# Expert retrieval of a two-layer decoder trunk: gathered expert rows replaced by whole expert tables streamed once a layer

## The chip, the cores and the metric

The kernel runs on one NeuronCore of a Trainium2 chip, in float32 throughout, and is written engine by engine with semaphores between the engines. The metric is the device time of one execution in microseconds, the median of three runs. The trace comes from one profiled execution. All times in it count from the first instruction of the span.

## What is computed

Two layers over 256 tokens of width 1024. Layer 0 mixes with RWKV-7 and an mLSTM, layer 1 with a gated attention of 16 heads; each is followed by a norm, an expert retrieval block and another norm. The change is in the retrieval, which the reference does for blocks of 128 tokens:

```python
q = (xb @ w_q).reshape(T, PEER_HEADS, 2, PEER_DHALF)          # 8 heads, 2 halves of 128
s1 = jnp.einsum('thd,hnd->thn', q[:, :, 0], sub_k1)           # 128 keys a half
s2 = jnp.einsum('thd,hnd->thn', q[:, :, 1], sub_k2)
v1, i1 = lax.top_k(s1, K); v2, i2 = lax.top_k(s2, K)          # K = 16
cand = (v1[..., :, None] + v2[..., None, :]).reshape(T, PEER_HEADS, K * K)
sc, ci = lax.top_k(cand, K)
eid = e1 * PEER_NKEYS + e2                                    # of 128*128 experts
gate = jax.nn.softmax(sc.astype(jnp.float32), axis=-1)
act = jax.nn.gelu(jnp.einsum('td,thkd->thk', xb, u_tab[eid]), approximate=False)
return jnp.einsum('thk,thkd->td', gate * act, v_tab[eid])
```

Each token picks 8 x 16 = 128 of 16384 experts. An expert has a row u (its hidden unit is gelu(x.u)) and a row v, both of 1024 numbers. The layers have tables of their own.

## The kernel before

Tokens are two blocks of 128 (`NB`), one token a partition. Weights come in strips of 256 columns, 1 MiB each, which SyncE loads in the order of the list `strips` into a ring of three buffers (`wring`); a load waits until the strip three places earlier is used up. `project` (L617) multiplies a strip's eight 128x128 tiles with the transposed activations `xT` and sums in a PSUM bank. The eight banks are given out in the order of `bank_plan` (L187), and TensorE, which writes them, waits in `claim` until the former holder has been taken out by ScalarE or VectorE.

VectorE chooses the experts (`route`, L1814): top 16 by pairs of max, index and replace operations, a table of 256 sums a head, top 16 again, and one-hot products for the expert numbers. GpSimd then issues one indirect DMA a slot (`gather`, L587): 128 tokens' rows of a joined table u|v, 1 MiB, into a ring of ten (`RING`) places of the arena. For each row VectorE forms the 128 dot products with the residual `xres` (`Stream.dot`, L1870), ScalarE turns them into weights by gelu and gate and spreads each into a diagonal matrix (`Weights`, L1327 to L1340), and TensorE multiplies the diagonal with the gathered v row in two matmuls of 512 columns (`Experts.row`, L996), which adds the row to the block's sum in PSUM. GpSimd reuses a place when TensorE is through with its row.

There are 4 x 128 slots (two layers, two blocks). They flow in pairs, woven by hand into the rest: while block 0 and block 1 of layer 0 run out their rows, the queries and routing of the others go on, and layer 1's input projections, attention and queries are done once a block (`mixer1`, `mixer1_tail`), with a pair of rows after each strip or attention step (`strip_pairs`, `attention_pairs` and their like say how many). So the weights of layer 1 are loaded twice.

Of the kernel before, what the change touches and what calls it, by code (L numbers as in the profile page):

```python
# [27 lines left out]
U32 = mybir.dt.uint32  # L28
ALU = mybir.AluOpType
# [3 lines left out]
P = 128  # L33
# [23 lines left out]
EH = 8  # L57
# [5 lines left out]
FIRST_PAIR, LATER = PAIRS[:1], PAIRS[1:]  # L63
FIRST_GROUPS = ((0, 1), (1, 2)) + PAIRS[1:]
RING_PLACES = (2, 3, 4, 8, 1, 5, 6, 7, 0, 9)
RING, EARLY_ROWS, MIXED_ROWS = len(RING_PLACES), 4, 8
DIAGS = 8
NPAIRS = SLOTS // 2
PE_LAG, ROW_LAG = 1, 2

def first_pairs(g, hook):

    return 0 if g == 0 else int(hook in (2, 5)) if g == 1 else 1

def later_pairs(g, hook):

    return 1

def tail_pairs(hook):

    return int(hook in (0, 1, 2, 4, 5, 6))

def routed_pairs(g, hook):

    return int((8 * g + hook) % 3 != 2)

def pairs_before_exp(g):

    return sum(routed_pairs(j, i) for j in range(g + 1) for i in range(8 if j < g else 6))

NEW_PAIRS, EARLY_PAIRS = 2, 2
RMS_PAIRS = 2
OUT_PAIRS, NORM_PAIRS = 1, 3
QUERY_PAIRS = 1  # L100

def strip_pairs(i):

    return 1

def attention_pairs(s):

    return 2 if s < STEPS else 0  # L110

def on_vector(n, s):

    return False

def row_orders():

    pe, dve = {}, {}  # L120
    for n in range(2 * NB):
        for s in range(SLOTS):
            rows = dve if on_vector(n, s) else pe
            rows[(n, s)] = len(rows)
    return pe, dve

PE_ROW, DVE_ROW = row_orders()

def rows_before(rows, n):

    return sum(1 for m, _ in rows if m < n)

def gates_before(n, h):

    groups = FIRST_GROUPS if n == 0 else PAIRS
    earlier = len(FIRST_GROUPS) + (n - 1) * GROUPS if n else 0
    return earlier + next(i for i, (h0, h1) in enumerate(groups) if h0 <= h < h1) + 1  # L140

# [26 lines left out]

def attention_plan(b):

    order = []
    for s in range(STEPS + 2):
        if s < STEPS:
            order += [("att", FH * b + 2 * s), ("att", FH * b + 2 * s + 1)]
        if 1 <= s < STEPS + 1:
            order.append(("att_turn", STEPS * b + s - 1))
        if s >= 2 and (s - 2) % 4 == 3:
            order.append(("att_out", 2 * b + (s - 2) // 4))
    return order

NORMS = [(0, 0), (0, 1), (1, 0), (2, 0), (1, 1), (2, 1), (3, 0), (3, 1)]

NORM_LOADS = [sum(NORMS[i][0] != NORMS[i - 1][0] for i in range(1, e + 1)) + 1 for e in range(len(NORMS))]

def bank_plan():  # L187
# [12 lines left out]
    plan += [("x_turn", 2), ("peer_q", 2), ("peer_s", 1), ("experts", 2)]  # L200
    for h in range(2, EH):
        plan += [("peer_q", 1)] * (h < EH - 1) + [("peer_s", 1)]
    for b in range(NB):
        plan += [("experts", 2), ("x_turn", 2), ("fox_f", 1), ("fox_qk", 4), ("fox_v", 2), ("fox_og", 2), ("fox_rms", 4)]
        plan += [(name, 1) for name, _ in attention_plan(b)]
        plan += [("o_turn", 2), ("mix_out", 2), ("x_turn", 2)] + [("peer_q", 1), ("peer_s", 1)] * GROUPS
    plan += [("experts", 2)]
# [3 lines left out]
def build(nc, T, out):  # L211
    ROWS, NROWS = parameter_rows()
    ctx = ExitStack()
    with ctx:
# [13 lines left out]
        for name, n in bank_plan():  # L228
            for _ in range(n):
# [4 lines left out]
                fills[(name, k)] = max(fills.values(), default=0) + (name != "experts")  # L234
# [5 lines left out]
        turn, shared = 0, 8  # L240
        for name, k in order:
            if name == "experts":
                shared, at = 4, 4 + k % 4
            elif name == "att_out":
                at = 3
            elif name in ("att", "att_turn"):
                at = turn % 3
                turn += 1
            else:
                at = turn % shared  # L250
                turn += 1
# [21 lines left out]
        iota16 = sb("iota16", [P, TOPK])  # L273
# [16 lines left out]
        acc = masks[:]  # L290
# [20 lines left out]

        def add_strips(w, c0, c1, name, first, per):
# [17 lines left out]
        for b in range(NB):  # L330
            strips.append((T["l1_w_in_rest"].rearrange("p (k n) -> p k n", k=KT), P, "fox_f", b))
            add_strips("l1_w_in", 0, 2 * D, "fox_qk", 4 * b, 0.5)
            add_strips("l1_w_in", 2 * D, 3 * D, "fox_v", 2 * b, 0.5)
            add_strips("l1_w_in", 3 * D, 4 * D, "fox_og", 2 * b, 0.5)
            add_strips("l1_w_out", 0, D, "mix_out", 4 + 2 * b, 0.5)
            add_strips("l1_peer_wq", 0, 2048, "peer_q", EH + 1 + 4 * b, 0.5)
# [52 lines left out]

        ring = [cut(2 * D * place, 2 * D) for place in RING_PLACES]  # L390
        behind = lambda at, n: cut(RING * 2 * D + at, n)
        sc1 = behind(0, 2048).rearrange("p (i n) -> p i n", i=16)
        keyT = behind(4096, 2048).rearrange("p (i n) -> p i n", i=16)
        qT = behind(6144, 4096).rearrange("p (i n) -> p i n", i=16)
        sc = [behind(at, 2048).rearrange("p (i n) -> p i n", i=16) for at in (10240, 2048)]
        cand = behind(12288, 512).rearrange("p (h n) -> p h n", h=2)
        scr = behind(12800, 512)
        onehot = behind(13312, 512).rearrange("p (h k j) -> p h k j", h=2, k=TOPK)
# [1662 lines left out]
```

## Time and profile before

| | us |
|---|---|
| Median of three runs (1757.52 to 1759.15) | 1757.79 |
| Span of the profiled execution | 1748.6 |
| Its own time, by the median around it | about 9.2 more than the span |
| TensorE busy | 1519.2 |
| VectorE busy | 1062.6 |
| ScalarE busy | 605.5 |
| GpSimd busy | 581.8 |

The page prints no time of the profiled execution but its span, so the 9.2 us are the median less the span. Busy times are sums over records; on TensorE a float32 matmul leaves two records, and each record's end is modelled, so groups in a row can show more busy time than the starts of the next ones leave. Starts are the safer reading, and in the chain of work the pieces are cut at them. A weight load has an engine row of its own (PEld) and runs beside the matmul.

### The profile page before, as it was taken

To read this page: it belongs to the slowest core of one execution; us is meant where nothing else is said; L and a number is where in the kernel's file an instruction comes from. 1 tells how busy PE (TensorE), PEld (TensorE's weight loads), DVE (VectorE), ACT (ScalarE), POOL (GpSimd) and SP (SyncE) were. 2 spreads that over 40 slices of the span, in tenths; PEclk is the share of its full clock that TensorE was granted. 3 is DMA by queue.
4 is the path that set the end of the run, shared out by engine and by line. 5 is a ranking of instruction groups with operands and counts; after the bars stand their busy time and mean duration, and the time that the engine had idled before them with its cause. 6 is when DMAs were issued, how large, how long until landed. Compare 5 with 4: busy or idle time off the path is not lost.

```text
span 1748.6 us, 18660 instructions
## 1 busy us (share of the span) xinstructions
PE 1519.2 (87%) x6028; PEld 906.1 (52%) x6028; DVE 1062.6 (61%) x2507; ACT 605.5 (35%) x1767; POOL 581.8 (33%) x561
## 2 busy tenths in 40 slices
PE   8999998998777779989899879988999978777775
PEld 7789887663222336654457437654557423222222
DVE  1695545677888873335546467655556468864554
ACT  1435312333333332246522332356632333332222
POOL 2000002245444532324332433324442535444331
PEclk9999989999999999999999999999999999999999
DMA  7320216999999999999999999999999999999996
GB/s 254 100 97 26 75 72 262 374 389 427 427 426 427 426 427 422 426 427 427 426 422 425 424 427 424 426 426 427 427 367 424 395 427 427 427 427 427 427 427 266
DMA packets 92929, 638.46 MB, mean 365 GB/s; under 512 B 11168, under 2 KB 13216, under 8 KB 16544
## 3 DMA queue, kind: packets, MB, share of 16 engines
q0 software_dynamic: 73728, 536.90, 73.2%
q1 hardware_dynamic: 19104, 100.35, 14.6%
q8 instruction: 50, 0.82, 0.2%
q14 instruction: 47, 0.39, 0.1%
HBM read 636.17 MB, written 1.05 MB: 364 GB/s over the span
## 4 chain that ended last, share of the span: by engine, by line
PE 55%; DMA 30%; DVE 7%; ACT 5%; issue 2%; POOL 1%; SPq 0%; ACTq 0%; POOLq 0%; DVEq 0%
DMA arena<-l_peer_uv,arena 29%; PE psum L996 25%; PE psum L620 15%; PE psum L977 4%; DVE arena L1870 3%; POOL arena L587 1%; PE psum L731 1%; PE psum L721 1%; PE psum L841 1%; PE psum L730 1%; PE psum L904 1%; PE psum L630 1%; ACT L1327 1%; PE psum L922 1%; ACT early L1340 1%
## 5 line engine op out<-in xcount | busy, mean ns | idle before, releaser
L587 POOL DMA_INDIRECT arena<-l_peer_uv,arena x512 | 568.6, 1111 | 1057.9 <-PE psum L996 828.9
L1870 DVE CUSTOM_DVE_ANT_0 arena<-arena,xres 128x1024 f32<-128x1024 f32 x512 | 619.4, 1223 | 409.9 <-DMA arena<-l_peer_uv,arena 405.3
L996 PE MATMUL psum<-arena 128*128 128x512 f32 x1024 | 477.8, 611 | 93.8 <-ACT arena L1340 93.7
L996 PE MATMUL psum<-arena,early 128*128 128x512 f32 x1024 | 474.4, 608 | 96.5 <-ACT early L1340 87.7
L996 PEld LDWEIGHTS psum<-arena,early 128*128 128x128 f32 x1024 | 188.8, 192 | 355.4 <-issue 209.0
L996 PEld LDWEIGHTS psum<-arena 128*128 128x128 f32 x1024 | 190.3, 194 | 352.2 <-issue 208.3
L620 PE MATMUL psum<-xT,wring 128*128 128x128 f32 (+2 forms) x1664 | 257.8, 314 | 3.1 <-ACT xT L1121 3.0
L620 PEld LDWEIGHTS psum<-xT,wring 128*128 128x128 f32 (+1 forms) x1664 | 236.1, 190 | 35.7 <-issue 12.8
L1327 ACT ACTIVATE arena<-arena 128x2 f32<-128x2 f32 x256 | 52.0, 203 | 579.3 <-DVE arena L1870 579.0
L1121 ACT COPY arena<-psum 64x256 f32<-64x256 f32 (+3 forms) x144 | 62.0, 453 | 226.1 <-PE psum L620 138.1
L1332 ACT ACTIVATE arena<-arena 128x1 f32<-128x1 f32 x512 | 123.4, 287 | 24.1 <-ACT arena L1327 0.4
L1340 ACT ACTIVATE early<-ident,arena 128x128 f32<-128x128 f32 x256 | 86.9, 387 | 0.0
L1340 ACT ACTIVATE arena<-ident,arena 128x128 f32<-128x128 f32 x256 | 86.9, 387 | 0.0
L977 PE MATMUL psum<-wring,xT 128*128 128x256 f32 x256 | 58.0, 380 | 0.0
L977 PEld LDWEIGHTS psum<-wring,xT 128*128 128x128 f32 x256 | 48.4, 190 | 13.9 <-issue 5.7
L1327 ACT ACT_TABLE_LOAD x41 | 52.6, 1283 | 0.7
L1796 DVE MAX8 arena<-arena 128x8 f32<-128x128 f32 (+1 forms) x96 | 26.1, 326 | 33.0 <-ACT arena L1121 32.4
L1870 DVE DVE_READ_ACCUMULATOR2_ANT arena<- 128x1 f32 x512 | 42.2, 82 | 0.0
L1385 ACT ACTIVATE arena<-psum 128x512 f32<-128x512 f32 x8 | 4.8, 597 | 82.4 <-PE psum L620 82.4
L1962 DVE CUSTOM_DVE_ANT_0 arena<-psum,causal_ts 128x128 f32<-128x128 f32 (+1 forms) x32 | 10.2, 355 | 37.8 <-PE psum L1046 33.4
L1800 DVE FIND_INDEX8 arena<-arena 128x8 uint32<-128x128 f32 (+1 forms) x96 | 31.6, 330 | 0.0
L1801 DVE MATCH_REPLACE8 arena<-arena 128x128 f32<-128x128 f32 (+1 forms) x96 | 30.8, 321 | 0.0
(241 smaller groups left out, 1176.4 us busy)
## 6 DMA issues: line engine op xcount, KB each, us to landing
wring<-l_w_in SPq DMA_DIRECT2D x46, 1024.0 KB
wring<-l_peer_wq SPq DMA_DIRECT2D x22, 1024.0 KB
wring<-l_w_out SPq DMA_DIRECT2D x11, 1024.0 KB
arena<-l_peer_uv,arena POOLq DMA_INDIRECT x512
ln_par<-l_ln_g SPq DMA_DIRECT2D x6, 512.0 KB
ln_par<-l_ln_b SPq DMA_DIRECT2D x6, 512.0 KB
arena<-l_peer_keys SPq DMA_DIRECT2D x2, 1024.0 KB, 8.0
arena<-l_peer_wq SPq DMA_DIRECT2D x2, 1024.0 KB, 4.9
```

The costliest lines, as they stand in the source:

```text
L587: pool.indirect_dma_start(out=ring[g % RING], out_offset=None, in_=T[f"l{l}_peer_uv"], in_offset=bass.IndirectOffsetOnAxis(ap=eid[:, b, s: ...
L620: last = mm(ps, w[:, k, c0:c0 + cols], xT[:, k, tok], start=(k == 0), stop=(k == KT - 1))
L977: last = mm(ps[:, i * STRIP:(i + 1) * STRIP], lhs(kt), w[:, kt, :], start=(kt == 0), stop=(kt == KT - 1))
L996: last = mm(self.ps[c], diag[k % DIAGS], ring[g % RING][:, D + c * 512:D + (c + 1) * 512], start=not self.begun, stop=True, skip_group_che ...
L1121: return nc.scalar.copy(out_, in_)
L1327: af(ga[:, self.b, 2 * p:2 * p + 2], hid[:, self.b, 2 * p:2 * p + 2], ACT.Gelu).then_inc(S("gelued"), 1)
L1332: af(w, w, ACT.Copy, scale=gate[:, self.b, s:s + 1]).then_inc(S("weights"), 1)
L1340: af(diag[k % DIAGS], ident[:], ACT.Copy, scale=ga[:, self.b, s:s + 1]).then_inc(S("diags_made"), 1)
L1796: st.then(v.max(vals[:, i, 0:8], src[:, i, :]))
L1800: st.then(v.max_index(idx[:, i, 0:8], vals[:, i, 0:8], src[:, i, :]))
L1801: st.then(v.match_replace(scratch[:, i, :], vals[:, i, 0:8], src[:, i, :], -BIG))
L1870: v.tensor_tensor_reduce(out=u, in0=u, in1=xres[:, self.b, :], scale=1.0, scalar=0.0, op0=ALU.mult, op1=ALU.add, accum_out=hid[:, self.b, ...
```

## The change

The joined table and all 512 gathers go. Each layer streams its whole u table and then its whole v table through the strip ring, 64 strips of 256 experts each, for all 256 tokens at once. TensorE forms the hidden values of all experts (two tiles of 128 experts a strip, 256 tokens wide), ScalarE applies gelu into an arena array `H` with experts on the partitions (128 tiles, 2 x 128 tokens). VectorE still routes, but keeps the two key numbers and the gate of each choice (`chosen`). TensorE transposes them so that a token's 128 choices lie along the partitions. For each token GpSimd makes a plain one-hot matrix of the second key and VectorE one of the first key times the gate; one 128x128 matmul of the two gives that token's dense 128x128 gate matrix. Four tokens (a "quad") fill a bank. `expert_items` sets where the quads stand among the strips: block 0's 32 quads follow strips 15 to 46, one each, block 1's follow strips 48 to 62, two or three each. ScalarE copies a quad's gates to the tiles of `H` that are not there yet, VectorE multiplies them into those that are; later strips' gelu goes to a side buffer (`fresh`) and VectorE multiplies it in (`mix_strip`). Then `weighted_sum` multiplies every tile of `H` with the v table, into four banks at once.

Nothing of layer 1 is woven with experts any more: attention (`mixer1`) is done for both blocks together, with input strips used for all 256 tokens, the output projection of block 0 inside block 1's attention, and the probabilities' copy moved from ScalarE to VectorE. Its output weights and query weights are still loaded once a block.

```diff
+TILES = NK
+TABLE_STRIPS = TILES // 2
+QUADS = P // 4
+HELD = 3
+    quads_after = {15 + q: [(0, q)] for q in range(QUADS)}
+    for j in range(48, 63):
+        n = 3 if j in (54, 60) else 2
...
-            def gather(l, b):
...
-                    pool.indirect_dma_start(out=ring[g % RING], out_offset=None, in_=T[f"l{l}_peer_uv"],
-                                            in_offset=bass.IndirectOffsetOnAxis(ap=eid[:, b, s:s + 1], axis=0)
-                                            ).then_inc(S(f"row{g % RING}"), 16)
+            def one_hots(n):
...
+                for t in range(4):
+                    c = 4 * q + t
+                    last = pool.tensor_scalar(plain[n % 2][:, t, :], iota[:], turned[:, b, 1, c:c + 1], None, ALU.is_equal)
+                last.then_inc(S("plain_hots"), 1)
...
-                    for c in range(2):
-                        last = mm(self.ps[c], diag[k % DIAGS], ring[g % RING][:, D + c * 512:D + (c + 1) * 512],
-                                  start=not self.begun, stop=True, skip_group_check=True)
...
+            def spread(l, b, q):
...
+                pe.wait_ge(S("gated_hots"), n + 1)
+                pe.wait_ge(S("plain_hots"), n + 1)
+                for t in range(4):
+                    last = mm(ps[:, t, :], plain[n % 2][:, t, :], gated[n % 2][:, t, :], start=True, stop=True)
+                done(last, "gmat")
...
+            def hidden(l, j):
...
+                for i in range(2):
+                    last = project(ps[:, i, :], w, P * i, P)
+                done(last, "hid")
...
+            def weighted_sum(l):
...
+                    for i in range(2):
+                        for c in range(2):
+                            last = mm(sums[b][c], H[:, b, 2 * j + i, :], flat[:, i * D + c * 512:i * D + (c + 1) * 512],
...
-                def pair(self, p):
...
-                        af(diag[k % DIAGS], ident[:], ACT.Copy, scale=ga[:, self.b, s:s + 1]
-                           ).then_inc(S("diags_made"), 1)
...
+            def spread_raw(l, b, q):
...
+                copy(H[:, b, i:TILES, 4 * q:4 * q + 4], ps[:, i:TILES, :]).then_inc(S("gmat_raw"), 1)
...
-                def dot(self, s):
...
-                    v.tensor_tensor_reduce(out=u, in0=u, in1=xres[:, self.b, :], scale=1.0, scalar=0.0, op0=ALU.mult,
...
+            def gated_hots(n):
...
+                for t in range(4):
+                    c = 4 * q + t
+                    last = ts(gated[n % 2][:, t, :], iota[:], turned[:, b, 0, c:c + 1], turned[:, b, 2, c:c + 1],
+                              ALU.is_equal, ALU.mult)
...
+                x = H[:, b, 0:i, 4 * q:4 * q + 4]
+                dve.wait_ge(S("gmat_raw"), n + 1)
+                taken(tt(x, ps[:, 0:i, :], x, ALU.mult), "gmat")
+                if q < QUADS - 2:
+                    gated_hots(n + 2)
...
+            def mix_strip(l, j):
...
+                        last = tt(x, x, fresh[j % 2][:, b, :, 0:n[b]], ALU.mult)
```

How the instructions stand, at the places that matter. On TensorE in layer 0, after the first query scores (L922), before: a query strip (L620), its scores and some pairs of gathered rows (L996) take turns.

```order
L922 MATMUL psum<-arena 128x128 x4
L996 MATMUL psum<-arena 128x512 x4
L620 MATMUL psum<-xT,wring 128x256 x16
L922 MATMUL psum<-arena 128x128 x4
L996 MATMUL psum<-arena 128x512 x4
L996 MATMUL psum<-arena,early 128x512 x4
```

The rows of experts stand in the query stage, each behind its own DMA, dot products and diagonal.

On TensorE after the change, from the last query scores of layer 1 (L916) on: 15 strips of the hidden step (L614, 16 matmuls each), the transposes of the choices (L975), then a strip and a quad (L985) in turn.

```order
L916 MATMUL psum<-arena 128x128 x4
L614 MATMUL psum<-xT,wring 128x256 x240
L975 MATMUL psum<-ident,arena 128x128 x3
L614 MATMUL psum<-xT,wring 128x256 x16
L985 MATMUL psum<-masks 128x128 x4
L614 MATMUL psum<-xT,wring 128x256 x16
L985 MATMUL psum<-mrows 128x128 x4
L614 MATMUL psum<-xT,wring 128x256 x16
```

No 512-column row is left among them; the expert work now waits for table strips and hot tiles only.

On TensorE after the change at the end of layer 1: the last strips of the hidden step with block 1's quads, a strip with three among them, and then the weighted sum (L1012).

```order
L614 MATMUL psum<-xT,wring 128x256 x16
L985 MATMUL psum<-mrows 128x128 x4
L985 MATMUL psum<-masks 128x128 x4
L985 MATMUL psum<-mrows 128x128 x4
L614 MATMUL psum<-xT,wring 128x256 x16
L985 MATMUL psum<-masks 128x128 x4
L985 MATMUL psum<-mrows 128x128 x4
L614 MATMUL psum<-xT,wring 128x256 x16
L985 MATMUL psum<-masks 128x128 x4
L985 MATMUL psum<-mrows 128x128 x4
L614 MATMUL psum<-xT,wring 128x256 x16
L1012 MATMUL psum<-wring,arena 128x512 x512
```

All 512 matmuls of 512 columns of a layer now stand in one piece at its end.

## Rows read from the trace of the kernel before

**Rows 1.** Page, busy time: us (share of the span) xinstructions of each engine

```profile
span 1748.6 us, 18660 instructions
...
PE 1519.2 (87%) x6028; PEld 906.1 (52%) x6028; DVE 1062.6 (61%) x2507; ACT 605.5 (35%) x1767; POOL 581.8 (33%) x561
```

**Rows 2.** Page, 40 slices of the span: tenths busy, granted clock, DMA, GB/s

```profile
PE   8999998998777779989899879988999978777775
...
PEclk9999989999999999999999999999999999999999
DMA  7320216999999999999999999999999999999996
GB/s 254 100 97 26 75 72 262 374 389 427 427 426 427 426 427 422 426 427 427 426 422 425 424 427 424 426 426 427 427 367 424 395 427 427 427 427 427 427 427 266
```

**Rows 3.** Page, DMA queues: packets, MB, share of 16 engines

```profile
q0 software_dynamic: 73728, 536.90, 73.2%
q1 hardware_dynamic: 19104, 100.35, 14.6%
```

**Rows 4.** Windows: busy (records) of PE, PEld, DVE, ACT, POOL; clock, DMA, GB/s

```profile
350.00:400.00 50.00, 50.00 (x168) 29.69 (x167) 36.10 (x102) 19.41 (x67) 20.09 (x19) 1.00 0.97 394
...
500.00:550.00 50.00, 37.00 (x80) 14.37 (x80) 43.31 (x123) 15.26 (x53) 22.59 (x22) 1.00 1.01 427
```

**Rows 5.** Chain of work in order of time: start us, us, what, records

```profile
336.31 6.87 PE psum L996 x16
...
350.08 0.89 PE psum L922 x8
350.98 13.74 PE psum L996 x32
...
386.25 6.91 PE psum L620 x32
...
682.88 3.57 PE psum L620 x32
```

**Rows 6.** Timeline of PE, query strips: start us, us, engine, line, operation

```profile
297.23 7.07 PE L620 MATMUL psum<-xT,wring 128*128 128x256 f32 x32
```

**Rows 7.** Groups by form, weight loads: count, busy us, mean ns, idle before

```profile
L620 PEld LDWEIGHTS psum<-xT,wring 128*128 128x128 f32 x1648 | 234.4, 191 | 34.2 <-issue 12.8 <-ACT xT L1121 3.9 <-DMA wring<-l_peer_wq 1.8
L996 PEld LDWEIGHTS psum<-arena 128*128 128x128 f32 x1024 | 190.3, 194 | 352.2 <-issue 208.3 <-ACT arena L1340 142.2 <-ACT early L1340 0.5
```

**Rows 8.** Timeline of PE, attention's start and end, block 0 and block 1

```profile
790.86 0.49 PE L1043 MATMUL psum<-arena 64*128 64x128 f32 x4
...
869.32 0.61 PE L1078 MATMUL psum<-ident,arena 128*128 128x128 f32 x4
...
1183.83 0.70 PE L1043 MATMUL psum<-arena 64*128 64x256 f32 x4 [2.54 <-DVE arena L1943]
...
1267.47 1.06 PE L1078 MATMUL psum<-ident,arena 128*128 128x128 f32 x8 [0.94 <-DVE arena L1953]
```

**Rows 9.** Groups by form, side engines

```profile
L1646 DVE TENSOR_TENSOR arena<-psum,masks 128x512 f32<-128x512 f32 x16 | 10.4, 688 | 1.6 <-PE psum L699 1.6
L1546 DVE TENSOR_SCALAR arena<-psum,dcol 128x128 f32<-128x128 f32 x8 | 2.4, 346 | 0.1
L1121 ACT COPY arena<-psum 128x512 f32<-128x512 f32 x52 | 29.8, 588 | 200.1 <-PE psum L620 134.2 <-PE psum L977 37.3 <-PE psum L922 12.7
L1408 ACT ACTIVATE arena<-psum,cexp 128x512 f32<-128x512 f32 x8 | 4.8, 681 | 0.0
L1411 ACT ACTIVATE arena<-arena 128x512 f32<-128x512 f32 x8 | 4.4, 617 | 0.0
L519 POOL TENSOR_SCALAR_AFFINE_SELECT ident<-ident 128x128 f32<-128x128 f32 x1 | 0.3, 286 | 0.1
```

**Rows 10.** Timeline of the end: last sum and store

```profile
1738.96 1.28 DVE L1908 SCALAR_TENSOR_TENSOR xres<-xres,psum 128x512 f32<-128x512 f32 x2 [4.89 <-PE psum L996]
...
1744.67 0.34 SPq L510 DMA_DIRECT2D out<-xres  x1
```

More of the change, by code:

```diff
@@ L87, in routed_pairs @@
[L87 to L125, printed above, removed]
@@ new lines, with strips_ahead, spread_tokens @@
+ITEMS = expert_items()
+def strips_ahead():
+    ahead, n = {}, 0
+    for kind, b, q in ITEMS:
+        if kind == "hid":
+            n += 1
+        elif kind == "gmat":
+            ahead[(b, q)] = n
+    return ahead
+AHEAD = strips_ahead()
+assert 0 < min(AHEAD.values()) and max(AHEAD.values()) < TABLE_STRIPS
+def spread_tokens(j, b):
+    return 4 * sum(AHEAD[(b, q)] <= j for q in range(QUADS))
+FIRST_MIXED = min(j for j in range(TABLE_STRIPS) if spread_tokens(j, 0) or spread_tokens(j, 1))
@@ L1037, in mixer1, with attention @@
+            def attention(b, beside):
                 w = P * (b + 1)
@@ L1293, in peer_scores0 @@
                 taken(copy(sc[1][:, 0:4, :], full(act, "peer_s", 2).rearrange("p (q n) -> p q n", q=4)), "peer_s")
-                ex.pairs(2)
-                def head(h):
+                for h in range(2, EH):
                     if h < EH - 1:
@@ new lines, in hidden @@
+            def hidden(l, j):
+                ps = full(act, "hid", TABLE_STRIPS * l + j).rearrange("p (i b n) -> p b i n", i=2, b=NB)
+                spread = [spread_tokens(j, b) for b in range(NB)]
+                m = MIXED_STRIPS * l + j - FIRST_MIXED
+                if j >= FIRST_MIXED and m >= 2:
+                    act.wait_ge(S("hid_mixed"), m - 1)
+                tiles = slice(2 * j, 2 * j + 2)
+                if spread == [0, 0]:
+                    last = af(H[:, :, tiles, :], ps, ACT.Gelu)
+                else:
+                    for b, n in enumerate(spread):
+                        if n:
+                            last = af(fresh[j % 2][:, b, :, 0:n], ps[:, b, :, 0:n], ACT.Gelu)
+                        if n < P:
+                            last = af(H[:, b, tiles, n:P], ps[:, b, :, n:P], ACT.Gelu)
+                taken(last, "hid")
@@ L1812, in _, with route @@
             gates_done = [0]
-            def route(l, b, groups, between):
+            def route(n, groups, between):
+                b = n % NB
                 vv = v16.rearrange("p (h two) k -> p h two k", two=2)
@@ L1944, in mixer1, with add_mixed, attention @@
+            def add_mixed(b, i):
+                x = halves(b)[i]
+                k = 4 + 2 * b + i
+                taken(stt(x, x, ALPHA, full(dve, "mix_out", k), ALU.mult, ALU.add), "mix_out")
+                dve.wait_ge(S("mix_out_taken"), k + 1)
+                half_stats(b, i)
+            def attention(b, beside):
                 w = P * (b + 1)
```

919 lines of the change are left out of this document (457 added, 462 removed).

## The prediction

> **What bounds the kernel now.** I read the page's head, its slices and its queues first, then two windows, then the chain of work in order of time, and last the groups by form. TensorE is busy for 87% of the span, more than any other engine [rows 1], but that share is a mean over two kinds of stage. In the slices the DMA row stands at 9 and the bytes at about 427 GB/s from slice 10 almost to the end [rows 2]; 536.90 MB of the 638 MB are rows gathered by the indirect DMAs, 100.35 MB are weights and the like [rows 3]. So from about 400 us on the transfers are full. In a pure gather stretch (500 to 550 us) TensorE is busy for 37.00 of 50 us and waits for rows. Where the query strips of layer 0 are interleaved (350 to 400 us) it is busy for all 50.00 [rows 4]. The kernel is thus bound by the gather, with TensorE close behind it: 1748.6 - 1519.2 = 229 us of idle TensorE are all the room that any added matmul work has.
>
> The unit prices are the pieces of the chain in which one matmul row follows the other without a gap [rows 5]. A projection of a 256-column strip for 256 tokens (16 matmuls 128x256, 32 records) takes 6.91 us, 0.432 a matmul; 16 matmuls 128x512 take 13.74 us, 0.859 each; the same strip for 128 tokens (16 matmuls 128x128) takes 3.57 us, 0.223 each; four 128x128 score matmuls take 0.89 us. 
>
> *What comes, in transfers.* 2 layers x 128 table strips of 1 MiB are 268.4 MB in place of 536.9. The input weights of layer 1 are read once and not once a block (17.3 MB less). That leaves about 351 MB, 823 us at 427 GB/s. A strip needs 1.049 MB / 427 GB/s = 2.46 us and is used for about 6.9 us, with three buffers, so I cost the streaming at nothing: it is covered by the strip before. Only the query strips of one block (3.57 us each) run close to it.
>
> *What comes, on TensorE.* A token's 128 dot products become the products of all 256 tokens with all 16384 experts. Per layer and strip of 256 experts the hidden step is 16 matmuls 128x256, and the weighted sum 8 matmuls 128x512 (2 expert tiles x 2 token blocks x 2 halves). In all that is 2048 matmuls 128x256 which TensorE didn't have, at 0.432, +885 us; and 1024 matmuls 128x512, exactly as many as the gathered rows took, at 0.859, no saving. The gate matrix adds 128 quads of four 128x128 matmuls at 0.89, +114 us. The work is float32 as before and keeps its price. So TensorE's share grows by 999 us where 229 were free. As a floor: 1519.2, less the 72 us by which the old rows' busy time (952 us by records) is above 1024 x 0.859, plus 999, is 2446 us of matmul alone.
>
> *The sum by stages*, TensorE as the path. (a) Up to the first 256-wide query strip at 297.23 us nothing changes [rows 6]. Then 6 strips at 6.91 and 7 score groups at 0.89 follow without pairs of expert rows between them: 344.9 us. (b) Layer 0's experts: 64 x 6.91 = 442.2, 64 quads x 0.89 = 57.0, two transposes of the choices 1, 64 x 6.87 (eight matmuls 128x512 [rows 5]) = 439.7: 940 us. (c) The attention layer, now with no expert rows inside: both blocks' transposes and the first three strips at 128 tokens 22 (80 matmuls x 0.223 and two copies); 14 strips x 6.91 = 96.7; 8 root-mean-square sums of 512 columns 6.9; after the last of them 7.6 for ScalarE and VectorE (a table load of about 1.3, eight exponentials at 0.617, one logarithm at 0.681 and one product at 0.69) [rows 9]. Attention took 790.86 to 869.32 for block 0 and 1183.83 to 1267.47 for block 1, each with 16 pairs of rows at 3.43 (a quarter of 13.74) inside [rows 8], so 23.6 and 28.7 remain. The output projection of block 0 goes into block 1's attention (4 x 3.45, half of a 6.91 strip, and 3 of turning: 45.5 in all). Two norms that the queries wait for cost 16, eight query groups (two strips at 3.57, a score group at 0.89, 1.0 of copy) 72.2, block 1's output projection 16.8. Together 307 us. (d) Layer 1's experts 940. (e) From the last matmul to the end 9.7 as now: the last sum starts at 1738.96 and the span ends at 1748.6 [rows 10].
>
> *The side engines.* Every quad waits for four one-hot tiles of GpSimd and four gated ones of VectorE, and its bank for a ScalarE copy and a VectorE product. No row shows a one-hot; the nearest are an affine select 128x128 on GpSimd, 286 ns, and a VectorE scalar operation 128x128 out of PSUM, 346 ns [rows 9]. That is 1.1 us and 1.4 us a quad; product and copy are at most a 128x512 each, 0.69 and 0.59 [rows 9]. In the first half of a layer one quad comes every 7.8 us. In the last 15 strips 32 quads come in 15 x 6.91 + 32 x 0.89 = 132 us, one every 4.1 us. VectorE needs 2.1 us of that plus some 0.7 a quad for products on late strips, GpSimd 1.1: covered. Only a strip with three quads (two a layer) makes TensorE wait: its third quad needs the first one's copy, product and hot tiles, about 3 us, against 0.89 of matmul. I take 2 us each, 8 in all; the bounds are 0 and about 60 (0.5 a quad, if strided 16-byte pieces double the copies and products). Behind a waiting quad stands the next strip's 6.91 us, with eight banks of slack on the readers' side, so VectorE's routing between two quads stays hidden as long as a piece of it is shorter than that.
>
> Sum: 344.9 + 940 + 307 + 940 + 9.7 + 8 = 2550 us of span. The median of 1757.79 is 9.2 over the profiled span; with the same around it, **2559 us**, 46% more than before.
>
> **A rule against this reading.** The matmul records of a strip follow each other without a gap at 1.00 clock, and twice the matmuls take twice the time, 6.87 against 13.74 [rows 5]. The weight loads beside them are 191 and 194 ns each, one a record [rows 7]: 32 a hidden strip are 6.1 us, 16 a weighted strip 3.1. The Trainium skill (Trainium Kernel Development and Optimization, Performance Expectations) calls matmul busy time a bad measure, since matmuls are pipelined, and judges headroom by the busy share of weight loads. By that rule a weighted strip would be under half full. The even spacing of the pieces speaks against it here; what such headroom would give is rival 2.
>
> **Rivals.** *1. The side engines set the pace of the quads.* If a quad needs more than 4.1 us on VectorE or GpSimd, the last 15 strips stretch; at 6 us each, 32 x 1.9 x 2 layers = +122 us, 2680. For it: the one-hots have no row, and the pieces of the product are only four elements long. Against it: GpSimd's operation would have to take 1.5 us where the nearest takes 286 ns, and VectorE's three times its rows.
>
> *2. The matmul stream has headroom and only weight loads count.* Then a layer's strips cost 64 x (6.1 + 3.1) and the total is 345 + 307 + 10 + 9 + 116 + 2 x 64 x 9.2 = 1965 us, still slower. For it: 352 us of idle weight loads at one half of the old rows [rows 7]. Against it: the chain's starts are 6.91 apart with every operand long there.
>
> *3. The other side: the kernel stays bound by bytes.* If TensorE took a table strip as fast as it lands, 2.46 us, the total would be 344.9 + 307 + 9.7 + 9.2 + 116 + 256 x 2.46 = 1417 us. It is faster than now from 3.8 us a strip down ((1748.6 - 344.9 - 307 - 9.7 - 114) / 256). For it: the DMA row at 9 and half the gathered bytes. Against it: no row of a 128x256 or 128x512 group comes under 6.87 a strip, and the price would have to fall by 45%.
>
> *4. More waits in the attention layer*, where ScalarE, VectorE and TensorE hand small tiles on with nothing to fill in: up to +50 (clock at the lower level in gaps, strips late at 3.57 us), 2610; or -25 if norms and copies hide. This is the forecast's own width.
>
> **How the numbers follow.** The forecast with its width (2510 to 2615) 0.83; rival 1, 0.11; rival 2, 0.03; rival 3, 0.02; something within the measurement's reach of no change 0.01. Changes under about 0.2% can't be told from none here. The range goes from 2510 (30 less in the attention layer, no waits at the quads) to 2660 (50 more there, 60 at the quads); what is left out is most of rival 1 above 2660 and rivals 2 and 3. Faster 0.02, same 0.01, slower 0.97.
>
> **What the new profile would show.** TensorE busy for 95% or more of about 2550 us, near 2450 by records; DMA share near 0.35 in the expert stages, about 150 GB/s; pieces of 6.9 us a strip without gaps; the attention layer some 305 us long; GpSimd under 10% busy. Wrong would be: strips well under 6.8 us; idle TensorE before the quads' matmuls, released by VectorE or GpSimd; strips waiting for a transfer.

## The result and the profile after

The changed kernel takes 2556.07 us, the median of four runs (2548.21 to 2559.58), beside 1757.65 us of the kernel before (1753.1 to 1759.15). The ratio is 1.454, with a 95% interval of 1.450 to 1.458. The profiled execution is the run of 2548.21 us, and its span is 2546.3.

The page, with the lines that answer to [rows 1 to 3]: span, busy time, three of the slice rows, and the queue of the strips.

```profile
span 2546.3 us, 26937 instructions
...
PE 2478.5 (97%) x10968; PEld 1812.8 (71%) x10968; DVE 696.0 (27%) x2228; ACT 343.6 (13%) x859; POOL 331.5 (13%) x561
...
PE   8999899999999999999999888999999999999998
...
DMA  6202244433333344444444145443433335444443
GB/s 224 70 33 93 88 136 151 146 133 133 133 121 111 133 171 159 149 150 157 155 141 166 67 165 204 162 149 137 141 134 128 116 113 173 149 151 159 153 149 116
...
q1 hardware_dynamic: 52048, 349.40, 39.8%
```

The picture has turned round. The DMA row stands at 3 to 4 where it stood at 9, the software queue with its 536.90 MB is gone, and TensorE stands at 9 in nearly all slices, with three at 8 in the attention layer. Its busy time has risen from 1519.2 to 2478.5 us.

The stages as windows (length and busy time of PE, PEld, DVE, ACT and POOL with records, granted clock, DMA share, GB/s): layer 0's experts, the attention layer, layer 1's experts, and a stretch of the weighted sum. They answer to [rows 4].

```profile
347.52:1295.50 947.98, 941.85 (x3592) 642.75 (x3591) 215.06 (x775) 88.11 (x251) 158.82 (x256) 1.00 0.42 142
1295.50:1590.80 295.30, 265.98 (x1650) 236.23 (x1648) 77.08 (x247) 64.31 (x147) 0.00 (x0) 0.94 0.42 152
1590.80:2536.60 945.80, 939.67 (x3591) 641.40 (x3590) 215.29 (x775) 88.08 (x250) 159.38 (x256) 1.00 0.42 143
900.00:950.00 50.00, 50.00 (x117) 22.04 (x117) 0.00 (x0) 0.00 (x0) 0.00 (x0) 1.00 0.46 160
```

Each expert stage is about 947 us of nearly unbroken matmul. In that stretch of the weighted sum no other engine works at all, weight loads take 44% of the time, and TensorE has no gap. The chain of work in order of time shows the prices of [rows 5] again: a hidden strip, and 103 records of the weighted sum.

```profile
451.61 6.91 PE psum L614 x32
...
856.20 44.20 PE psum L1012 x103
```

A weighted strip is 16 records, and 44.20 / 103 x 16 is 6.87 us, the price taken. The groups behind the sum, by line (count, busy us, mean ns, idle before), answer to [rows 7, 9]: the weighted strips' weight loads, the one-hots of GpSimd and VectorE, and VectorE's product.

```profile
L1012 PEld LDWEIGHTS psum<-wring,arena 128*128 128x128 f32 x2048 | 389.1, 190 | 488.9 <-issue 488.8
L583 POOL TENSOR_SCALAR masks<-iota,arena 128x128 f32<-128x128 f32 x256 | 158.1, 632 | 1469.9 <-ACT arena L1189 1254.1
...
L1914 DVE TENSOR_SCALAR masks<-iota,arena 128x128 f32<-128x128 f32 x256 | 75.6, 360 | 30.1 <-ACT arena L1189 30.1
...
L1934 DVE TENSOR_TENSOR arena<-psum,arena 128x392 f32<-128x392 f32 (+35 forms) x128 | 66.3, 518 | 28.6 <-ACT arena L1189 27.7
```

VectorE's one-hot is near the 346 ns taken, and the product is inside its bound. GpSimd's one-hot is 632 ns where 286 were taken. Last, what TensorE waited for at the quads (L985) and ahead of the attention, in us, times and the longest:

```profile
PE psum L985 <- DVE arena L1934: 7.7, 4, 2.0
PE psum L1146 <- DVE arena L1986: 7.7, 1, 7.7
...
PE psum L985 <- issue: 4.6, 2, 2.3
```

Only 12.3 us of the whole span are waits at quads: 7.7 at the four strips that have three quads, and two times 2.3 at a place that the prediction did not name. No table strip waited for its transfer.

### The profile page after: what moved, and what is told of

Read it like the earlier page. It is cut to its first block, busy times and chain, and to the rows that moved or that the text cites. A ratio compares the mean times of both kernels' runs of the same rounds, so it can differ in the third digit from the quotient of the medians.

```text
span 2546.3 us, 26937 instructions
## 1 busy us (share of the span) xinstructions
PE 2478.5 (97%) x10968; PEld 1812.8 (71%) x10968; DVE 696.0 (27%) x2228; ACT 343.6 (13%) x859; POOL 331.5 (13%) x561
## 4 chain that ended last, share of the span: by engine, by line
PE 95%; DVE 2%; ACT 1%; DMA 1%; issue 0%; SPq 0%; DVEq 0%
PE psum L614 45%; PE psum L1012 35%; PE psum L985 4%; PE psum L1077 2%; PE psum L725 1%; PE psum L715 1%; PE psum L835 1%; PE psum L916 1%; PE psum L1112 1%; PE psum L724 1%; PE psum L624 1%; PE psum L898 1%; PE psum L967 0%; PE psum L1169 0%; ACT arena L1189 0%
## 5 line engine op out<-in xcount | busy, mean ns | idle before, releaser
L614 PE MATMUL psum<-xT,wring 128*128 128x256 f32 (+1 forms) x5568 | 1158.1, 368 | 4.3 <-ACT xT L1189 2.8
L614 PEld LDWEIGHTS psum<-xT,wring 128*128 128x128 f32 x5568 | 1000.7, 191 | 128.9 <-ACT xT L1189 4.1
L1012 PE MATMUL psum<-wring,arena 128*128 128x512 f32 x2048 | 879.3, 592 | 0.0
L1012 PEld LDWEIGHTS psum<-wring,arena 128*128 128x128 f32 x2048 | 389.1, 190 | 488.9 <-issue 488.8
L583 POOL TENSOR_SCALAR masks<-iota,arena 128x128 f32<-128x128 f32 x256 | 158.1, 632 | 1469.9 <-ACT arena L1189 1254.1
L583 POOL TENSOR_SCALAR mrows<-iota,arena 128x128 f32<-128x128 f32 x256 | 160.8, 643 | 206.8 <-PE psum L985 206.8
L1189 ACT COPY arena<-psum 128x512 f32<-128x512 f32 (+33 forms) x249 | 89.3, 370 | 228.1 <-PE psum L614 124.8
L1914 DVE TENSOR_SCALAR masks<-iota,arena 128x128 f32<-128x128 f32 x256 | 75.6, 360 | 30.1 <-ACT arena L1189 30.1
L985 PE MATMUL psum<-masks 128*128 128x128 f32 x512 | 67.9, 275 | 8.3 <-issue 4.6
L1914 DVE TENSOR_SCALAR mrows<-iota,arena 128x128 f32<-128x128 f32 x256 | 75.1, 358 | 0.0
L985 PEld LDWEIGHTS psum<-masks 128*128 128x128 f32 x512 | 66.0, 192 | 11.8 <-issue 5.3
L985 PE MATMUL psum<-mrows 128*128 128x128 f32 x512 | 67.8, 275 | 4.0 <-DVE arena L1934 4.0
L985 PEld LDWEIGHTS psum<-mrows 128*128 128x128 f32 x512 | 65.7, 192 | 6.7 <-DVE arena L1934 4.3
```

The source lines that it names most:

```text
L583: last = pool.tensor_scalar(plain[n % 2][:, t, :], iota[:], turned[:, b, 1, c:c + 1], None, ALU.is_equal)
L614: last = mm(ps, w[:, k, c0:c0 + cols], xT[:, k, tok], start=(k == 0), stop=(k == KT - 1))
L985: last = mm(ps[:, t, :], plain[n % 2][:, t, :], gated[n % 2][:, t, :], start=True, stop=True)
L1012: last = mm(sums[b][c], H[:, b, 2 * j + i, :], flat[:, i * D + c * 512:i * D + (c + 1) * 512], start=(j == 0 and i == 0), stop=(j == TABLE ...
L1189: return nc.scalar.copy(out_, in_)
L1914: last = ts(gated[n % 2][:, t, :], iota[:], turned[:, b, 0, c:c + 1], turned[:, b, 2, c:c + 1], ALU.is_equal, ALU.mult)
```

## The experiments

The theory is that the columns of float32 matmuls are the bound: 256 strips at 6.9 us. The rivals are bytes, weight loads and the side engines.

**Half of the hidden step.**

```diff
-                    last = project(ps[:, i, :], w, P * i, P)
+                    for k in range(KT // 2):
+                        last = mm(ps[:, i, :], w[:, k, P * i:P * (i + 1)], xT[:, k, :], start=(k == 0), stop=(k == KT // 2 - 1))
```

> Leaves out half of the hidden step: each of the two tiles of a u strip is multiplied with four of the eight 128-wide pieces of the residual, 8 matmuls 128x256 a strip in place of 16. Transfers, gates and weighted sum stay. Theory (columns of float32 matmul are the bound): 128 strips x 8 x 0.432 us = 442 us less, 2114 us. In the last 15 strips of a layer a quad then comes every (15 x 3.46 + 32 x 0.89) / 32 = 2.5 us, and GpSimd's four one-hots at 0.64 us take 2.56, so up to 15 us a layer may be given back there: 2114 to 2145. Rival, side engines pace the quads: if they need the 4.1 us a quad that the last strips give them now, 32 x 1.6 x 2 = 102 us come back, about 2216. Rival, bytes: no change, 2556, since every strip is still loaded whole.

Measured: 2115.36 us, ratio 1.206 (1.201 to 1.211), 441 us below the changed kernel. Half the columns took away half the time of the step to within 2 us (442 were forecast). The rival on the side engines falls: with a quad every 2.5 us in the last strips nothing like 100 us came back, and no wait for GpSimd stands at the quads. The rival on bytes falls too, since each strip was still loaded whole. This run halves the weight loads along with the columns; the narrow pieces below tell the two apart.

**Half of the weighted sum.**

```diff
-                    for i in range(2):
+                    for i in range(1):
...
-                                      start=(j == 0 and i == 0), stop=(j == TABLE_STRIPS - 1 and i == 1), skip_group_check=True)
+                                      start=(j == 0 and i == 0), stop=(j == TABLE_STRIPS - 1), skip_group_check=True)
```

> Leaves out half of the weighted sum: of the two expert tiles of a v strip only the first is multiplied, 4 matmuls 128x512 a strip in place of 8. Transfers, hidden step and gates stay. Theory (columns): 128 x 4 x 0.859 = 440 us less, 2116 us, with strips 3.44 us apart and a strip's transfer at 2.46 us still hidden. Rival, bytes: no change, 2556. A mixture, in which the transfer of a v strip takes more than 3.44 us when strips are used this fast, would lie between, and the strips would then wait for DMA.

Measured: 2126.74 us, ratio 1.212 (1.207 to 1.217), 429 us below the changed kernel, 11 short of the forecast. Its waits have a row that the changed kernel hasn't, so at 3.44 us a strip the transfer begins to show:

```profile
PE psum L1012 <- DMA wring<-l_peer_v: 5.9, 6, 1.8
```

That is the mixture named in the expectation, and 6 of the 11 us; where the other 5 went was not followed up.

**A quarter of the bytes.**

```diff
-                    sp.dma_start(strip_buffer(i)[:, :, 0:w], src).then_inc(strip_loaded(i), 16)
+                    ks = slice(0, KT // 4) if strips[i][2] in ("hid", "table") else slice(0, KT)
+                    sp.dma_start(strip_buffer(i)[:, ks, 0:w], src[:, ks, :]).then_inc(strip_loaded(i), 16)
```

> Loads only the first quarter of every table strip (two of its eight pieces, 256 KiB in place of 1 MiB); the matmuls run on what the buffer held, all of them. Transfers fall from 351 to about 150 MB. Theory (columns of matmul): the time stays, 2556 within 8 us, and the strips stay 6.9 us apart. Rival, bytes or the ports of the transfers hold TensorE back: a gain, up to 2556 - 256 x (6.9 - 2.46) = 1420 us if they were all of it.

Measured: 2557.52 us (2554.06 to 2561.82), the time of the changed kernel. (Two of the 256 strips were still loaded whole.) The same stretch of the weighted sum, as a window:

```profile
900.00:950.00 50.00, 50.00 (x118) 22.13 (x117) 0.00 (x0) 0.00 (x0) 0.00 (x0) 1.00 0.12 37
```

37 GB/s in place of 160, and the matmuls follow each other as before (118 records for 117). The streaming was covered whole, as costed, and the rival on bytes falls.

**The same columns in narrow pieces.**

```diff
-                    last = project(ps[:, i, :], w, P * i, P)
+                    for b in range(NB):
+                        last = project(ps[:, i, b * P:(b + 1) * P], w, P * i, P, slice(b * P, (b + 1) * P))
```

> The hidden step's matmuls are 128 columns wide in place of 256, the two token blocks apart: 32 matmuls 128x128 a strip for 16 of 128x256, so the same columns with twice the weight loads. Theory (columns): 32 x 0.223 = 7.14 us a strip for 6.91, 29 us more, 2585. Rival, weight loads count: 64 loads at 0.191 us are 12.2 us a strip, 128 x 5.3 = 680 us more, 3236.

Measured: 2587.65 us, ratio 1.474 (1.467 to 1.480), 32 us above the changed kernel; 29 were forecast. From its TensorE timeline, a strip (64 records) and the quad behind it:

```profile
505.86 7.31 PE L614 MATMUL psum<-xT,wring 128*128 128x128 f32 x64
513.00 1.06 PE L985 MATMUL psum<-masks 128*128 128x128 f32 x8
```

The starts are 7.14 us apart. Twice the weight loads cost 3%, so the columns set the time, and the loads next to nothing of it. The same row shows why a mean duration is no price: 64 loads at their mean of 0.19 us would be 12.2 us, and they went by in 7.14, since one load runs into the next.

**The kernel again, and with its quads spread evenly.** First the base, unchanged:

> The changed kernel as it is, as the base for the next one on the same chip: 2556 within 5 us, TensorE waiting 12.3 us in all at six quads (four with VectorE's product named, two with the first quad of block 1).

Measured: 2556.86 us, ratio 1.455 (1.452 to 1.458), with 7.7 and 4.6 us of waits at the quads. Then the schedule:

```diff
-    for j in range(48, 63):
-        n = 3 if j in (54, 60) else 2
-        quads_after[j], left = left[:n], left[n:]
+    for j in range(47, 63):
+        quads_after[j], left = left[:2], left[2:]
...
-        if j in (14, 47):
+        if j in (14, 45):
```

> Block 1's choices are transposed after strip 45 in place of 47, and its 32 quads follow strips 47 to 62, two each, so that no strip has three and GpSimd has its first one-hots ready. Theory (the six waits at quads, 12.3 us in all, come from GpSimd's late start, 8 x 0.64 us behind the transposes, and from the third quad of a strip, which waits for the product of the first): all six go, 12 us less than the changed kernel beside it, about 2544, a ratio of 0.995. Rival, the waits are of the quads themselves (a product or a one-hot that is too long) and only move: no gain, and the waits named at the quads stay near 12 us.

Measured: 2545.39 us, ratio 1.447 (1.445 to 1.450), 11.5 us less by the medians, beside the changed kernel on the same chip. The time agrees with the 12 us forecast, the reason only in part. The 7.7 us at the three-quad strips are gone, but the other row stands as it was:

```profile
PE psum L984 <- issue: 4.6, 2, 2.3
```

GpSimd now had its first one-hots for block 1 ready two strips ahead of the quad (its row starts at 699.51 and takes 2.34 us, and the quad's turn came behind 714), so GpSimd was not what the quad waited for. The timelines of the changed kernel show it: VectorE (a strip's product, then gated one-hots), GpSimd (plain one-hots), and TensorE.

```profile
716.08 0.42 DVE L1946 TENSOR_TENSOR arena<-arena,early 128x256 f32<-128x256 f32 x1 [6.81 <-ACT arena L1390]
716.43 1.11 DVE L1914 TENSOR_SCALAR masks<-iota,arena 128x128 f32<-128x128 f32 x4
```

```profile
709.28 2.33 POOL L583 TENSOR_SCALAR masks<-iota,arena 128x128 f32<-128x128 f32 x4 [21.13 <-ACT arena L1189]
```

```profile
717.64 1.13 PE L985 MATMUL psum<-masks 128*128 128x128 f32 x8 [2.28 <-issue]
```

GpSimd was done at 711.6. VectorE stood idle for 6.81 us, because its program mixes strip 48 first and that strip's gelu was still to come; only then did it make the gated one-hots, and TensorE started when the first four were there, at 717.6. "issue" in the row means only that the profile named no releaser. In the run with half of the hidden step the same two waits do have one, VectorE's one-hots:

```profile
PE psum L985 <- DVE masks L1915: 4.8, 2, 2.4
```

That leaves 3.8 of the 11.5 us. A part of it can be seen at the first three-quad strip of the changed kernel: a wait, then a slow strip. TensorE's timeline, and the two strips behind the wait as windows:

```profile
773.81 1.20 PE L985 MATMUL psum<-masks 128*128 128x128 f32 x8 [1.86 <-DVE arena L1934]
774.80 8.73 PE L614 MATMUL psum<-xT,wring 128*128 128x256 f32 x32
783.37 1.05 PE L985 MATMUL psum<-mrows 128*128 128x128 f32 x8
```

```profile
774.80:783.40 8.60, 8.60 (x35) 7.29 (x34) 1.95 (x6) 0.22 (x1) 3.48 (x7) 0.81 0.00 0
783.40:791.00 7.60, 7.60 (x45) 6.90 (x44) 3.99 (x12) 1.15 (x5) 4.85 (x8) 1.00 0.42 140
```

Nor is it a matter of the place: in the trace of the base run above, a second trace of the same kernel, the very same wait is followed by a strip of 8.59 us:

```profile
828.55 1.13 PE L985 MATMUL psum<-mrows 128*128 128x128 f32 x8 [1.99 <-DVE arena L1934]
829.52 8.76 PE L614 MATMUL psum<-xT,wring 128*128 128x256 f32 x32
```

```profile
829.52:838.11 8.59, 8.59 (x34) 7.26 (x33) 1.90 (x6) 0.18 (x1) 3.58 (x7) 0.80 0.01 2
```

In that trace a slow piece of about 1.7 us follows each of the four three-quad waits, in the first trace only one of the four. So the waits that the even schedule removes cost between 1.7 and some 7 us beyond their own length, which is enough for the 3.8; the share in the medians was not measured.

**VectorE's first one-hots ahead of the mixing.** On top of the even schedule:

```diff
-                            if (j, q) == (1, 0):
-                                first_hots(l, 1)
                             spread(l, j, q)
+                            if (j, q) == (0, QUADS - 1):
+                                first_hots(l, 1)
                             return
```

> As even_quads, and VectorE makes block 1's first gated one-hots right behind block 0's last quad, before it mixes the next strip. even_quads left two waits of 2.3 us at block 1's first quad, so GpSimd's late start was not their cause. Theory now: VectorE, in the order of its program, first mixes the strip in front and then makes the gated one-hots (the trace of the changed kernel shows its product of the strip, four one-hots in 1.1 us, then TensorE), so both waits go: no wait at any quad, 4.6 us less than even_quads, about 2541 beside a before of 1758, a ratio near 1.4455. Rival, GpSimd after all: the two waits stay at 2.3 us.

Measured: 2539.07 us, ratio 1.448 (1.444 to 1.451). By the ratios the two schedules can't be told apart, since the 4.6 us are too little, so the forecast of the time is not confirmed. By the trace they can: the quads' line no longer stands in the list of TensorE's waits at all. Its VectorE timeline shows the one-hots in the gap that stood empty, 4.5 us ahead of the next product of a strip:

```profile
704.67 1.16 DVE L1913 TENSOR_SCALAR masks<-iota,arena 128x128 f32<-128x128 f32 x4
705.75 1.17 DVE L1913 TENSOR_SCALAR mrows<-iota,arena 128x128 f32<-128x128 f32 x4
711.40 0.42 DVE L1945 TENSOR_TENSOR arena<-arena,mrows 128x256 f32<-128x256 f32 x1 [4.48 <-ACT arena L1389]
```

GpSimd's work is where even_quads had it, so the wait belonged to VectorE's order.

**GpSimd's one-hots twice.**

```diff
-                for t in range(4):
-                    c = 4 * q + t
-                    last = pool.tensor_scalar(plain[n % 2][:, t, :], iota[:], turned[:, b, 1, c:c + 1], None, ALU.is_equal)
+                for again in range(2):
+                    for t in range(4):
+                        c = 4 * q + t
+                        last = pool.tensor_scalar(plain[n % 2][:, t, :], iota[:], turned[:, b, 1, c:c + 1], None, ALU.is_equal)
+                    if not again:
+                        st.then(last)
+                        st.settle()
```

> GpSimd makes every quad's four one-hots twice (8 x 0.64 us and a wait for its own first four, about 5.3 us a quad). In the first half of a layer a quad comes every 7.8 us and hides it. In the last 15 strips TensorE needs 4.1 us a quad. Theory (side engines are hidden as long as a quad takes them under 4.1 us, and pace above it): 32 x (5.3 - 4.1) = 38 us a layer and some 5 at the first quad, less the 4 of the three-quad waits that this swallows: 78 us more in all, 2634 (2610 to 2650), idle TensorE before the quads' matmuls with GpSimd named. Rival, VectorE alone releases the quads: no change, 2556.

Measured: 2598.34 us, ratio 1.477 (1.473 to 1.481), 41.5 above the changed kernel beside it; 78 were forecast, so the mechanism is right and its size too large. The waits at the quads now name GpSimd, and its timeline gives the price:

```profile
PE psum L989 <- POOL mrows L584: 20.6, 17, 3.6
PE psum L989 <- POOL masks L584: 17.5, 12, 3.8
```

```profile
715.62 4.88 POOL L584 TENSOR_SCALAR mrows<-iota,arena 128x128 f32<-128x128 f32 x8
720.51 4.87 POOL L584 TENSOR_SCALAR masks<-iota,arena 128x128 f32<-128x128 f32 x8
725.36 5.03 POOL L584 TENSOR_SCALAR mrows<-iota,arena 128x128 f32<-128x128 f32 x8
```

Eight one-hots take about 4.87 us from start to start, 0.61 each, not 5.3, and the 5 us more at the first quad did not come: that wait stayed at 2.3. 32 x (4.87 - 4.13) x 2 is 47 us, and 7.7 of three-quad waits are swallowed: 40. That fits side engines deciding above the 4.1 us a quad that the prediction gave for the last strips; only one price above it was tried.

**Both matmul steps at bfloat16.** `high` takes a bfloat16 view of the same tile and every second element of it.

```diff
+high = lambda ap: ap.bitcast(mybir.dt.bfloat16)[..., 1::2]
...
+                wh, xh = high(w), high(xT[:])
...
-                    last = project(ps[:, i, :], w, P * i, P)
+                    for k in range(KT):
+                        last = mm(ps[:, i, :], wh[:, k, P * i:P * (i + 1)], xh[:, k, :], start=(k == 0), stop=(k == KT - 1))
...
-                            last = mm(sums[b][c], H[:, b, 2 * j + i, :], flat[:, i * D + c * 512:i * D + (c + 1) * 512],
+                            last = mm(sums[b][c], high(H[:, b, 2 * j + i, :]), high(flat)[:, i * D + c * 512:i * D + (c + 1) * 512],
```

> The hidden step and the weighted sum read only the upper 16 bits of each float32 (a bfloat16 view of the same tiles, every second element), so both multiply at bfloat16 and lose the lower bits; strips, bytes, waits and the gate matrices stay as they are. Theory (the float32 price of a column is the bound): if a bfloat16 matmul costs a quarter, a table strip takes 1.7 us of TensorE and its transfer's 2.46 us is next: a layer is 15 x 2.5 + 32 strips with a quad each and 32 more quads at 2.6 to 3 us (GpSimd's 4 x 0.64, or VectorE's one-hots, product and mixing) + 64 x 2.46, about 375, and the whole 345 + 295 + 2 x 375 + 12 = 1400 us (1380 to 1480), faster than the kernel before. Rival, the price is of the columns and weight loads whatever the type: 2556. Rival, strided 16-bit reads cost as much as 32-bit ones on the operand side: between, near 2000.

Measured: 1546.43 us, ratio 0.879 (0.876 to 0.882). A second look on another occasion gave 1541.36. The same instructions on the same strips, with operands of half the width, are 1010 us faster, and faster than the kernel before. The loss against the kernel before was 799 us. With bytes and weight loads excluded by the runs above, this is the plainest evidence that the price of the float32 columns was the whole of it. The time is 146 us above the 1400 forecast, and the profile shows where. TensorE's waits, and windows of the first half of the quads, the second half, and the weighted sum:

```profile
PE psum L1015 <- DMA wring<-l_peer_v: 126.1, 107, 4.0
PE psum L996 <- DMA wring<-l_peer_u: 37.6, 34, 2.7
PE psum L986 <- issue: 28.8, 30, 1.5
PE psum L986 <- POOL mrows L584: 16.2, 15, 1.5
```

```profile
450.00:500.00 50.00, 40.20 (x338) 34.04 (x336) 49.10 (x182) 19.91 (x62) 37.05 (x56) 1.00 0.81 296
520.00:580.00 60.00, 46.69 (x376) 41.00 (x375) 48.35 (x144) 13.42 (x59) 59.13 (x98) 0.97 0.54 193
600.00:750.00 150.00, 102.77 (x408) 36.76 (x408) 0.00 (x0) 0.00 (x0) 0.00 (x0) 0.98 0.96 366
```

Now three others share the pace. VectorE, with routing and quads, is busy for 49.10 of 50 us; then GpSimd for 59.13 of 60; then the transfers, at 366 GB/s. In the last window 408 records are 51 strips, 2.94 us each, for 2.46 at 427 GB/s; from first to last matmul the two weighted sums took 194 and 202 us, where 157 each had been costed, and that is about 81 of the 146. Its strips wait one by one:

```profile
594.55 1.97 PE L1015 MATMUL psum<-wring,arena 128*128 128x512 bf16 x8 [1.39 <-DMA wring<-l_peer_v]
597.54 1.98 PE L1015 MATMUL psum<-wring,arena 128*128 128x512 bf16 x8 [1.01 <-DMA wring<-l_peer_v]
```

Why a strip lands every 2.94 us and not every 2.46 was not tried. One thought is the ring of three, in which a buffer is asked for only when its strip is used up; but that would leave the DMA engines idle, and their busy share in the last window is 0.96, at 366 GB/s, where the gathers of the kernel before had 1.01 at 427 [rows 4]. So by the profile most of the gap is that a strip keeps the DMA engines busy longer per byte than a gather did. The 427 was the gathers' rate, and the reason for the difference stays open.

**Only the weighted sum at bfloat16** (the second half of the edit above).

> Only the weighted sum reads the upper 16 bits; the hidden step stays float32. Theory: a v strip takes the 2.97 us of its transfer that bf16_both showed in layer 0 (64 strips in 190 us) for 6.87, 128 x 3.9 = 499 us less than the changed kernel, 2057 us, still slower than before: with a mean of 4.9 us a table strip the change is above the break-even of 3.8 us, so both steps are needed. Rival, most of the gain of bf16_both is in the hidden step: above 2200.

Measured: 2080.32 us, ratio 1.184 (1.178 to 1.189). 476 us are gained in the one step, and the kernel is still slower than before: with one strip at 6.9 and the other near 3 the mean is above the 3.8 us that the prediction gave as the break-even. With both steps it is below, and the kernel is faster. So that point was tested from either side. Of the 23 us above the forecast 18 are in the two sums, which take 200 and 198 us for 190 each; the 190 was itself too low, since with both steps at bfloat16 they took 194 and 202.

**Bfloat16 with the better order of quads.**

> bf16_both with the order of even_first. Theory: in bf16_both the second half of the quads goes at GpSimd's pace (four one-hots after four one-hots, 2.45 us a quad, without a gap), the first half at VectorE's (routing and quads, busy for 49 of 50 us), and the v strips at that of their transfers. Only the start of block 1's quads and the three-quad strips improve: 5 to 12 us a layer, 1522 to 1536. Rival, TensorE's waits are set by the order alone: the 65 us of waits at quads shrink to under 20, near 1500.

Measured: 1533.01 us, ratio 0.874 (0.870 to 0.878), within the forecast, though its interval meets that of the version with the old order (0.876 to 0.882), so a gain from the order is not shown. The waits at the quads are 66 us in all, after 68 in that version, and 35.5 of them name GpSimd, so they are the pace of the side engines and not the order. Its median is the lowest of all the kernels here, at the price of the lower 16 bits of every operand of the two steps.

## Why the prediction was right, and where it was off

*The bound.* That 229 us of idle TensorE could not take 999 us of new matmuls was the whole case, and the runs bear it out from both sides: half of either step gives back its half (441 and 429 us for 442 and 440), and cheaper columns take off 1010 us, more than the 799 lost.

*Unit prices.* 6.91, 6.87 and 0.89 us were read from gapless pieces of the old chain [rows 5] and stand unchanged in the new one.

*(a) To the end of the queries:* 347.5 for 344.9. The first wide query strip began at 299.77 for 297.23 [rows 6]; the rest took its time. In the second trace of the same kernel the stage ended at 343.92, so the 2.6 us are spread between executions.

*(b), (d) Experts:* 948.0 and 945.8 us, where 940 and 4 for the three-quad strips were summed. Over matmul there are 3.9 us at two such strips (4 forecast), 2.3 at block 1's first quad (none forecast) and, in layer 0, 1.7 in the slow strip behind a wait. The step that missed is "GpSimd 1.1: covered", in its size: the one-hot was taken at 286 ns from an affine select, and measured 632. GpSimd was busy for 13% where under 10% was expected. Covered it was all the same, 2.5 us a quad under 4.1, so the error cost nothing here. In the bfloat16 kernel it sets the pace of the second half of the quads. The 2.46 us of a strip's transfer, taken at the gathers' 427 GB/s, was too low in the same harmless way: the DMA share in these stages is 0.42 where near 0.35 was expected, at no more bytes (142 and 143 GB/s for about 150).

*What the prediction overlooked* was not a duration but an order: it asked how long a quad's pieces take, and not what VectorE's program does between two blocks. A strip's mixing stood ahead of the one-hots that TensorE needed.

*(c) The attention layer:* 295.3 for 307, the largest error (299.7 in the second trace). The gap ahead of attention is 7.7 for 7.6, and the matmuls up to it 125.3 for 125.6. Block 0's attention is 17.9 for 23.6 and block 1's 42.0 for 45.5. Both came from differences of old times less 16 pairs at 3.43 [rows 8], so what else the old attention waited for between pairs was counted as its own: in block 1 eight waits for ScalarE's diagonals, of 0.62 to 0.77 us each, 5.1 in all, as this one:

```profile
1189.22 3.70 PE L996 MATMUL psum<-arena,early 128*128 128x512 f32 x8 [0.63 <-ACT early L1340]
```

Queries and norms took 102.5 for 105.

*(e)* 9.7 for 9.7. Sum: 347.5 + 948.0 + 295.3 + 945.8 + 9.7 = 2546.3, for 2550.

*Around the span* 9.2 us were added and 1.9 measured. The 9.2 were mostly the spread of the runs, which was read as an overhead: later runs of the kernel before took 1748.57 to 1763.33 us, and each was only 1.7 to 2.6 longer than its own span. The profiled run of the changed kernel was the shortest of four, at a granted clock of 0.985 for 0.981 to 0.982 in the others, and the median stands 7.9 above it. So the 3 us between 2556 and the forecast are luck: this term and the attention's were 7 and 12 too large, the experts' and the query stage's 6 and 3 too small, and the rest is that spread. What the prediction earned is the bound and its unit prices.

*The rivals.* Bytes: no change with a quarter of them. Weight loads: twice as many cost 32 us, not 680. The Trainium skill (Trainium Kernel Development and Optimization, Performance Expectations) takes the busy share of weight loads, beside MFU (the share of peak arithmetic), and not matmul busy time, as the measure of how close a kernel is to its roofline. By the weight loads alone more than half of each weighted strip would have been headroom; this trace disagrees, with loads at 22.04 of 50 us and no gap between matmuls. Side engines: at 2.5 us a quad they were hidden, at 4.87 they set the pace. More waits in the attention layer: it came out 12 us shorter than costed, not longer.

## What to carry over

Before trading gathered bytes for dense matmul, price the new columns at the type in use from a gapless piece of the old chain, and set them against the idle time of TensorE; here the traffic fell by 45% and the time rose by 45%. Give the break-even per strip: it told at once that both steps, not one, had to become cheaper. A mean duration from a row whose records overlap is no price, and the wait that the profile put down to "issue" was found here in the program order of an engine that feeds TensorE.

## What was not expected of the hardware

A GpSimd compare of 128x128 float32 with one number a partition takes 0.61 us in a row of them, while four of VectorE's compare and multiply of the same shape took 1.11. A bfloat16 strip, read as every second 16-bit element of float32 tiles, took 1.87 us (the first three of layer 0 in 5.60) where the float32 strip took 6.91, so even through the strided view the type made it 3.7 times as fast. And a wait of TensorE of about 2 us could cost nearly as much again: behind one of 1.86 us the next strip ran at a granted clock of 0.81. Behind one of 1.99 us it ran at 1.00 in one execution and at 0.80 in another of the same kernel, so neither the length of the wait nor its place in the program decides it alone; what else does was not found.
